# Pool-branch products made in place and spread over the attention rounds, earlier fourth and fifth weight loads, values evicted on ScalarE, and no flush before the last quarter blocks

## The chip, the cores and the metric

One Trainium2 chip, eight cores. Every core runs the same program on its own 2048 tokens (one quarter of one of the two sequences) and recomputes the first half of the block for the 512 tokens before them, since attention looks back 8 chunks of 64. The cores exchange nothing. The time is the device time of the slowest core in microseconds (us), taken as the median of several runs.

Engines, as the profile names them: PE is TensorE (PEld its weight loads), DVE is VectorE, ACT is ScalarE, POOL is GpSimd, SP is SyncE. All work in order, each through its own list of instructions.

## The reference

One layer on x of shape (2, 8192, 1024), float32, with eight heads of 64:

```python
x = x + 0.5 * swiglu(rmsnorm(x, ffn1_norm), w_gate1, w_up1, w_down1)      # 1024 -> 2816 -> 1024
h = rmsnorm(x, mix_norm)
u = h @ w_in                            # pool channels 512 | q 512 | k 512 | v 512
y_pool = pool_mixer(u_pool, pool_w, pool_scale) @ w_branch_pool
y_attn = chunk_attention(q, k, v, rel_bias) @ w_branch_attn
gates  = sigmoid(h @ w_gate + b_gate)
x = x + (gates_A * y_pool + gates_B * y_attn) @ w_out
x = x + 0.5 * swiglu(rmsnorm(x, ffn2_norm), w_gate2, w_up2, w_down2)
out = rmsnorm(x, final_norm)
```

`pool_mixer` takes, for four groups of 128 channels, the trailing mean over 2, 4, 8 or 16 tokens less the token itself, multiplies each group by its own 128x128 matrix and scales each channel. `chunk_attention` lets each chunk of 64 queries see its own chunk and the 8 before it.

## The kernel before, in words

Activations lie transposed: channels on the 128 partitions, tokens along the free axis. The residual `xs` holds 1024 tokens in float32 as two halves of 512 (s = 0, 1), the normalised input `hs` the same in bf16. Tokens pass in three macro tiles: H (the 512 tokens before the core's own, only as far as keys, values and the last 16 pool channels), then A and B of 1024 tokens each. For A and B the order is FFN 1, `w_in_phase`, `attention`, `gates_phase`, `w_out_phase`, FFN 2.

**Weights** come through a ring of 5 slots, 1 MB of bf16 each (read from DRAM as float32 and cast on the way), by `load_slot` (lines 345 to 356). The transfers are issued by POOL in program order; each waits until the matmuls on the slot's last content are done. At the very start all slots are free, so the order of transfers is held by added waits: slot 1 behind the second of the four pairs of x blocks of the first half of tokens (`B_x[2][0]`), and slots 4 and 5 behind `B_x[6][1]`, the last pair of the second half (line 354). The four pairs of the second half are issued on SP once slot 1 has landed (lines 325 to 328). PE then works through the first five slots for half 0 (`ffn_up` with head=5), 32 matmuls of 512 columns per slot, and after that through the same five for half 1.

**Deferred work.** `tick()` (line 358) is called after most groups of matmuls. It runs what is due in the list `late` (mostly the matmuls with a block of ones that add up the squares of a norm), and then one item of `spread` or `side_work`. `take_sq` gives one of three buffers for squares and forces out what in `late` still reads it.

**w_in_phase** makes the pool channels (`up32`), keys, values and queries. `in_v` (line 730) computes 128 tokens of values in one PSUM bank; two DVE copies (lines 741, 743) put even and odd heads into `Vt` and one ACT copy writes the ones between them (line 746), which make the sum of the softmax. The sliding means (`pooling`, line 800) are `side_work` on DVE, and leave their result in `MX`.

**attention** (line 901) has 40 units: 2 halves x 4 pairs of heads x 5 key groups. A unit is `issue_S` (score matmuls into two of banks 0 to 3, a DVE add of the bias, an ACT exponential into one of four buffers), `issue_zero` (a DVE memset for some units) and `issue_PV` (products with the values and with the ones, into banks 4 and 5). After every fifth unit ACT does a logarithm and an exponential (lines 972, 974), DVE the product (line 976). The loop at line 989 goes in rounds of five units, written out by hand; `issue_PV(i)` comes about three units after `issue_S(i)`, and `d(k)` puts k of 64 chunks of gate matmuls between (line 874, 4 chunks to a group in bank 6 or 7, evicted by DVE at line 880), so that PE has work while ACT and DVE are on the scores. All is in program order on each engine, so a matmul that waits holds up what is behind it.

**The pool product** `pool_w` (line 841) is one matmul of 512 columns from `MX` (group g, half s), and an ACT eviction with the channel scale to `YP`. `YP` is the same memory as the queries `Q` (line 239), so all eight are issued in the last round and behind it, when the queries are no longer needed (lines 1013 to 1036). They take the two banks of the gate chunks in turn. `gates_phase` follows (line 1040): for each of 8 blocks m and 2 halves three groups, B (8 matmuls on `hs`), P (4 on `YP`) and T (4 on `ATT`, the attention's output), in a rotation of banks 0 to 4, then two sigmoids on ACT and three DVE operations, which use `vw`, in the memory of `MX`.

**The end.** In the last `ffn_down` the last three blocks m of half 1 are done in two quarters of 256 columns (`end_quarter`, line 626). Ahead of them `while late: tick()` (lines 677 and 678) runs out all deferred work, the last matmuls of the norm of half 0 among it.

Of the kernel before, what the change touches and what calls it, by code (L numbers as in the profile page):

```python
# [6 lines left out]
F32 = mybir.dt.float32  # L7
BF16 = mybir.dt.bfloat16
AF = mybir.ActivationFunctionType
# [14 lines left out]
RING_SLOTS = 5  # L24
# [153 lines left out]
def handoff(src, dst):  # L178
    for d in dst:
        for s in src:  # L180
            d.r.extend(s.r)
            if s.w is not None:
                d.r.append(s.w)

def build_nc():
# [10 lines left out]
    P = Prog()  # L196
    es = contextlib.ExitStack()
    with es:
# [37 lines left out]
        up32 = areg[:, 0:8320].bitcast(F32).rearrange("p (g t) -> p g t", g=4)  # L236
        MX = areg[:, 8320:12416].rearrange("p (c t) -> p c t", c=4)
        Q = areg[:, 12416:16512].rearrange("p (c t) -> p c t", c=4)
        YP = Q
        ATT = areg[:, 16512:20608].rearrange("p (c t) -> p c t", c=4)  # L240
        vw = areg[:, 8320:12416].bitcast(F32).rearrange("p (k t) -> p k t", k=4)

        def za_off(m):
            return 20608 + m * 2048 if m < 4 else (m - 4) * 2048
# [52 lines left out]
        def flat(ll):  # L297
            return [b for l in ll for b in l]
# [6 lines left out]
        late = []  # L305
# [3 lines left out]
        def nxt(kind, n):  # L309
            i = rot[kind]  # L310
            rot[kind] = (i + 1) % n
            return i

        def bank_ap(b, n=512, off=0):
            return ps[:, b * 512 + off: b * 512 + off + n]
# [29 lines left out]
        def load_slot(name):  # L345
            o, n = SLOT_OFF[name]
            i = nxt("ring", RING_SLOTS)
            nslot[0] += 1
            if nslot[0] == 1:
                h = n // 2  # L350
                P.op("pool", dma_fn(ring[:, i, 0:h], wst[:, o:o + h]), reads=[B_x[2][0]], writes=[B_head], dma="ringh")
                P.op("pool", dma_fn(ring[:, i, h:n], wst[:, o + h:o + n]), writes=[B_ring[i]], dma=f"ring{i}")
            else:
                extra = [B_x[6][1]] if 4 <= nslot[0] <= RING_SLOTS else []
                P.op("pool", dma_fn(ring[:, i, 0:n], wst[:, o:o + n]), reads=extra, writes=[B_ring[i]], dma=f"ring{i}")
            return i

        def tick():
            due = [x for x in late if x[0] <= 1]
            late[:] = [(n - 1, fn) for n, fn in late if n > 1]  # L360
            for _, fn in due:
                fn()
            if spread:
                spread.pop(0)()
            elif side_work:
                side_work.pop(0)()
# [301 lines left out]
        def ffn_down(f, subs, feeds, end=None):  # L668
            tail = 3 if len(subs) == 2 else 0
            for m in range(8 - tail):  # L670
                sl = load_slot(f"DN{f}_{m}")
                for s in subs:
                    dn(m, s, sl, feeds[s])
            last = [(m, load_slot(f"DN{f}_{m}")) for m in range(8 - tail, 8)]
            for s in subs:
                if s == 1 and end is not None:
                    while late:
                        tick()
                    for m in range(8):
                        for q in range(2):  # L680
                            B_xq[m][q].w = B_x[m][1].w
                            B_xq[m][q].r = list(B_x[m][1].r)
                    handoff([B_rtmp[1]], B_rq)
                    for q in range(2):
                        end_quarter(q, last, end)
                    continue
                for m, sl in last:
                    dn(m, s, sl, feeds[s])
# [41 lines left out]
        def in_v(mt, s, tb, sl):  # L730
            full = mt["full"]
            vs = (mt["blk0"] + s * 4 + tb) % KT_BLOCKS
            b = nxt("bank", NBANK)
            t0 = s * 512 + tb * 128
            mm_group(bank_ap(b),
                     [(hs[:, kc, t0:t0 + 128] if full else hh[:, kc, tb * 128:(tb + 1) * 128],
                       ring[:, sl, kc * 512:(kc + 1) * 512]) for kc in range(8)],
                     [(B_h[kc][s] if full else B_hh[kc]) for kc in range(8)] + [B_ring[sl]], b)
            vview = Vt[:, vs, :].rearrange("p (a c) -> p a c", c=192)
            bview = bank_ap(b).rearrange("p (a e d) -> p a e d", a=4, e=2)  # L740
            P.op("dve", (lambda e: e.tensor_copy(out=vview[:, :, 0:64], in_=bview[:, :, 0, :])),
                 reads=[B_bank[b]], writes=[B_v[vs]])
            P.op("dve", (lambda e: e.tensor_copy(out=vview[:, :, 128:192], in_=bview[:, :, 1, :])),
                 reads=[B_bank[b]], writes=[B_v[vs]])
            src = ones64 if full else hflagt
            P.op("act", (lambda e: e.activation(
                out=vview[:, :, 64:128], in_=src.unsqueeze(1).to_broadcast([128, 4, 64]), func=AF.Copy)),
                reads=[B_cc], writes=[B_v[vs]])
            tick()
# [91 lines left out]
        def pool_w(sl, g, s, b):  # L841
            cols = slice(s * 512, (s + 1) * 512)
            mm_group(bank_ap(b), [(ring[:, sl, g * 128:(g + 1) * 128], MX[:, g, cols])],
                     [B_mx[g], B_ring[sl]], b)
            P.op("act", (lambda e: e.activation(out=YP[:, g, cols], in_=bank_ap(b), func=AF.Identity,  # L845
                                                scale=cvt[:, C_PS + g:C_PS + g + 1])),
                 reads=[B_bank[b], B_const], writes=[B_yp[g][s]])

        UNITS = [([(-1, 0, 4)], (0, 128, 128), True),
# [51 lines left out]
        def attention(mt):  # L901
# [80 lines left out]
            def d(k):  # L982
                for _ in range(k):
                    if dense:
                        dense.pop(0)()

            n = len(units)
            slw = None
            for i in range(0, n, 5):
                last = i == n - 5  # L990
                if not i:
                    d(1)
                issue_S(i)
                tick()
                if i:
                    issue_zero(i - 1)
                    d(1)
                    issue_PV(i - 2)
                    issue_PV(i - 1)
                issue_S(i + 1)  # L1000
                issue_zero(i)
                tick()
                d(2)
                issue_S(i + 2)
                if divide:
                    divide.pop(0)()
                issue_zero(i + 1)
                d(5 if last else 4)
                issue_PV(i)
                issue_S(i + 3)  # L1010
                issue_zero(i + 2)
                tick()
                if last:
                    slw = load_slot("PW")
                    for g in range(3):
                        handoff(B_q[g], B_yp[g])
                    for g in range(2):
                        pool_w(slw, g, 0, DB[nxt("dense", 2)])
                d(1)
                issue_PV(i + 1)  # L1020
                issue_S(i + 4)
                issue_zero(i + 3)
                if last:
                    for s, g in ((0, 2), (1, 0)):
                        pool_w(slw, g, s, DB[nxt("dense", 2)])
                    handoff(B_q[3], B_yp[3])
                issue_PV(i + 2)
                tick()
            issue_zero(n - 1)
            pool_w(slw, 3, 0, DB[nxt("dense", 2)])  # L1030
            issue_PV(n - 2)
            pool_w(slw, 1, 1, DB[nxt("dense", 2)])
            pool_w(slw, 2, 1, DB[nxt("dense", 2)])
            issue_PV(n - 1)
            divide.pop(0)()
            pool_w(slw, 3, 1, DB[nxt("dense", 2)])
            rot["bank"] = 0
            assert not dense

        def gates_phase(mt):  # L1040
            handoff(B_mx, B_vw)
            for mq in range(4):
                sl = load_slot(f"GB{mq}")
                for m in (2 * mq, 2 * mq + 1):
                    for s in range(2):
                        cols = slice(s * 512, (s + 1) * 512)
                        o = (m % 2) * 2048
                        bB, bP, bT = (nxt("bank", NBANK) for _ in range(3))
                        mm_group(bank_ap(bB), [(ring[:, sl, o + kc * 128:o + (kc + 1) * 128], hs[:, kc, cols])
                                               for kc in range(8)],  # L1050
                                 [B_h[kc][s] for kc in range(8)] + [B_ring[sl]], bB)
                        mm_group(bank_ap(bP), [(ring[:, sl, o + 1024 + kc * 128:o + 1024 + (kc + 1) * 128],
                                                YP[:, kc, cols]) for kc in range(4)],
                                 [B_yp[g][s] for g in range(4)] + [B_ring[sl]], bP)
# [84 lines left out]
        for mt in (mtA, mtB):  # L1139
# [5 lines left out]
            drain()  # L1145
            handoff(flat(B_a) + B_xp, mixer_bufs)
            w_in_phase(mt)
            attention(mt)
            gates_phase(mt)
            to_h3 = lambda s: spread_xs(s, G3, 2)  # L1150
            w_out_phase([fed_norm(s, [2, 1], to_h3, False) for s in range(2)])
            drain()
# [96 lines left out]
```

How the kernel before makes its waits and increments, by code:

```python
        def emit(engname, eng, tail=None):  # L1191
            for fn, waits, ev, is_dma in P.ops[engname]:
                for k, v in waits:
                    eng.wait_ge(sems[k], v)
                ins = fn(eng)
                ins.then_inc(sems[ev[0]], 16 if is_dma else 1)
            if tail is not None:
                tail(eng)
# [4 lines left out]
                def tail(e):  # L1203
                    for k in P.cnt:
                        if k.startswith("st"):
                            e.wait_ge(sems[k], P.cnt[k])
```

## Time and profile before

| | |
|---|---|
| median of 3 runs | 1532.52 us (1531.72 to 1532.82) |
| the profiled execution | 1532.62 us |
| its span on the slowest core (core 6) | 1531.1 us |
| spans of the eight cores | 1524.2 to 1531.1 us |
| PE busy | 1479.2 us, 97% of the span |
| DVE, ACT, POOL busy | 556.8, 453.8, 66.6 us |
| granted TensorE clock, mean of each core | 0.994 to 0.997 |

The span is from the first to the last instruction of core 6; 1.5 us of the execution's time lie outside it. All rows are of core 6 where no other core is named. Times in a timeline are us from the span's start. "[0.21 <-ACT Pt L935]" is idle time of the engine just before the instruction and what ended it. A granted clock of 1.00 is 2.4 GHz, one of 0.50 is 1.2 GHz.

### The profile page before, as it was taken

Reading aid. Unit: us, or ns where it says so; the run is one execution under the profiler, and the core shown is the slowest. Engines: PE = TensorE matmul, PEld = TensorE weight load, DVE = VectorE, ACT = ScalarE, POOL = GpSimd, SP = SyncE. Lnnn points to the kernel's source line nnn. Section 1 sums busy time; section 2 is a strip of 40 time slices with the busy share of each in tenths; the row PEclk is TensorE's granted clock in tenths of the full one; section 3 lists DMA queues with packets and bytes.
Section 4 is the critical chain, followed back from the end, with each engine's and each line's share of the span. In section 5 each row is a group of like instructions: output and inputs, shape, how many; then the busy total and the mean of one; then the engine's idle time right before and its main releaser. Section 6 shows DMA issues by size and latency. Waiting matters only on the chain.

```text
span 1531.1 us, 20557 instructions; the slowest of 8 cores (1524.2 to 1531.1 us)
## 1 busy us (share of the span) xinstructions
PE 1479.2 (97%) x7474; PEld 672.8 (44%) x7598; DVE 556.8 (36%) x912; ACT 453.8 (30%) x676; POOL 66.6 (4%) x129
## 2 busy tenths in 40 slices
PE   6799999999999999999999999999999999999997
PEld 2244444444444444444444444444444444444444
DVE  2223234312366565323145322123466555211124
ACT  3212211211337733312222311111347634111112
POOL 0000000000000000000000000000000000000000
PEclk9899999999999999999999999999999999999999
DMA  8573245998741243643263983344531433442323
GB/s 193 144 133 61 48 76 88 185 182 143 134 77 37 57 79 60 138 83 57 48 131 73 187 217 65 57 76 80 90 56 29 84 71 68 83 75 48 63 49 110
DMA packets 32482, 142.89 MB, mean 93 GB/s; under 512 B 2816, under 2 KB 5248, under 8 KB 21888
## 3 DMA queue, kind: packets, MB, share of 16 engines
q0 software_dynamic: 18000, 115.09, 42.8%
q1 hardware_dynamic: 14384, 26.48, 5.3%
q8 instruction: 63, 1.03, 0.3%
q14 instruction: 35, 0.29, 0.1%
HBM read 248.25 MB, written 8.39 MB: 168 GB/s over the span
## 4 chain that ended last, share of the span: by engine, by line
PE 89%; DVE 3%; DMA 3%; ACT 2%; issue 2%; SPq 0%; DVEq 0%; ACTq 0%; POOL 0%; POOLq 0%
PE ps L400 77%; PE ps L388 4%; PE ps L874 3%; DMA xs<-xT 2%; PE ps L961 1%; DMA ring<-wst 1%; PE ps L923 1%; DVE hs L505 1%; DVE ps L931 1%; PE ps L456 1%; PE ps L433 1%; ACT Pt L935 1%; ACT ftmp L935 0%; DVE xs L657 0%; ACT L499 0%
## 5 line engine op out<-in xcount | busy, mean ns | idle before, releaser
L400 PE MATMUL ps<-hs,ring 128*128 128x512 bf16 x3598 | 803.5, 381 | 11.1 <-DMA ring<-wst 7.2
L400 PEld LDWEIGHTS ps<-hs,ring 128*128 128x128 bf16 x3672 | 360.5, 98 | 444.6 <-issue 15.4
L400 PE MATMUL ps<-areg,ring 128*128 128x512 bf16 (+1 forms) x1963 | 431.6, 372 | 6.3 <-ACT areg L845 3.9
L585 DVE TENSOR_TENSOR areg<-ftmp,ps 128x512 bf16<-128x512 f32 x198 | 135.9, 688 | 528.1 <-PE ps L400 501.0
L400 PEld LDWEIGHTS ps<-areg,ring 128*128 128x128 bf16 x2004 | 196.1, 98 | 226.6 <-issue 7.3
L583 ACT ACTIVATE ftmp<-ps 128x512 f32<-128x512 f32 x198 | 118.2, 597 | 521.7 <-PE ps L400 498.2
L318 POOL DMA_DIRECT2D ring<-wst x125 | 66.4, 532 | 1404.1 <-PE ps L400 1037.8
L599 DVE SCALAR_TENSOR_TENSOR xs<-ps,xs 128x512 f32<-128x512 f32 x69 | 47.6, 691 | 165.5 <-PE ps L400 136.8
L445 ACT ACTIVATE sqt<-xs 128x512 bf16<-128x512 f32 x56 | 35.3, 630 | 217.1 <-DVE xs L599 217.1
L505 DVE SCALAR_TENSOR_TENSOR hs<-xs,cvt,rtmp 128x512 bf16<-128x512 f32 x80 | 54.6, 746 | 36.4 <-ACT rtmp L501 36.4
L874 PE MATMUL ps<-hs,ring 128*64 128x512 bf16 x512 | 67.1, 385 | 0.0
L931 DVE TENSOR_TENSOR ps<-ps,biasT 128x512 f32<-128x512 f32 (+1 forms) x80 | 47.0, 589 | 51.6 <-PE ps L923 51.2
L422 ACT ACTIVATE sqt<-xs 128x512 bf16<-128x512 f32 x53 | 32.2, 626 | 71.0 <-DVE xs L1087 40.6
L935 ACT ACTIVATE Pt<-ps 128x1024 bf16<-128x1024 f32 x40 | 40.7, 1021 | 18.7 <-DVE ps L931 17.2
L935 ACT ACTIVATE ftmp<-ps 128x1024 bf16<-128x1024 f32 x40 | 40.7, 1021 | 17.3 <-DVE ps L931 15.5
L388 PE MATMUL ps<-areg,ring 128*128 128x512 bf16 x202 | 45.2, 379 | 0.2
L460 DVE TENSOR_TENSOR ftmp<-ftmp,sqt 128x512 f32<-128x512 f32 x45 | 31.0, 691 | 31.0 <-ACT sqt L445 30.8
L388 PE MATMUL ps<-hs,ring 128*128 128x512 bf16 x134 | 35.1, 396 | 7.3 <-DVE hs L505 7.2
L1062 ACT ACTIVATE ftmp<-ps,cvt 128x512 f32<-128x512 f32 x32 | 21.9, 686 | 61.0 <-PE ps L400 60.5
L874 PEld LDWEIGHTS ps<-hs,ring 128*64 128x64 bf16 x512 | 23.7, 109 | 27.7 <-issue 14.2
L923 PE MATMUL ps<-areg,Kt 64*128 64x384 bf16 (+3 forms) x256 | 31.1, 301 | 4.5 <-ACT Pt L935 2.2
L1067 DVE TENSOR_TENSOR areg<-ftmp,ps 128x512 f32<-128x512 f32 x32 | 22.0, 688 | 35.0 <-ACT ftmp L1062 29.8
(85 smaller groups left out, 621.6 us busy)
## 6 DMA issues: line engine op xcount, KB each, us to landing
ring<-wst POOLq DMA_DIRECT2D x81, 1024.0 KB, 8.4
ring<-wst POOLq DMA_DIRECT2D x40, 704.0 KB, 6.1
xs<-xT SPq DMA_DIRECT2D x3, 2048.0 KB, 23.3
outT<-xs SPq DMA_DIRECT2D x12, 512.0 KB, 22.9
areg<-xT SPq DMA_DIRECT2D x3, 1536.0 KB, 10.5
xs<-xT SPq DMA_DIRECT2D x8, 512.0 KB, 11.6
outT<-xs SPq DMA_DIRECT2D x8, 256.0 KB, 2.2
ring<-wst POOLq DMA_DIRECT2D x2, 512.0 KB, 9.3
```

Source lines behind the costliest of these rows:

```text
L318: return lambda e: e.dma_start(out=out, in_=in_)
L388: ins = t.matmul(out_ap, l, r, start=(i == 0), stop=(i == n - 1))
L400: ins = t.matmul(out_ap, l, r, start=(i == 0), stop=(i == n - 1))
L445: P.op("act", (lambda e: e.activation(out=sqt[:, qi, :], in_=src, func=AF.Square)), reads=[sbuf], writes=[B_sq[qi]])
L505: P.op("dve", (lambda e: e.scalar_tensor_tensor(out=dst, in0=src, scalar=cvt[:, gcol + kc:gcol + kc + 1], in1=rtmp[:, r * 512:(r + 1) * 51 ...
L583: P.op("act", (lambda e, bg=bg, ti=ti: e.activation(out=ftmp[:, ti, :], in_=bank_ap(bg), func=AF.Silu)), reads=[B_bank[bg]], writes=[B_tmp ...
L585: P.op("dve", (lambda e, bu=bu, ti=ti, j=j: e.tensor_tensor(out=a_ap(j, s), in0=ftmp[:, ti, :], in1=bank_ap(bu), op=ALU.mult)), reads=[B_t ...
L599: P.op("dve", (lambda e: e.scalar_tensor_tensor(out=xs[:, m, cols], in0=bank_ap(b), scalar=0.5, in1=xs[:, m, cols], op0=ALU.mult, op1=ALU. ...
L874: ins = t.matmul(ps[64 * e:64 * e + 64, b * 512:(b + 1) * 512], ring[:, sl[0], w0:w0 + 64], hs[:, kc, cols], start=(kc == 0), stop=(kc == 7))
L923: ins = t.matmul(bank_ap(b0 + e, n, pc), Kt[64 * e:64 * e + 64, p, col:col + 128], Q[64 * e:64 * e + 64, p, ql:ql + n], start=True, stop=True)
L931: P.op("dve", (lambda e: e.tensor_tensor(out=near, in0=near, in1=biasT[:, 2 * p:2 * p + 2, t0:t0 + nn], op=ALU.add)), reads=[B_bias], writ ...
L935: P.op("act", (lambda e: e.activation(out=P_aps[pi], in_=both, func=AF.Exp)), reads=[B_bank[b0], B_bank[b0 + 1]], writes=[B_P[pi]])
```

## The change

Five edits. (1) `YP` now lies in the memory of `MX`, so a pool product overwrites its own input, and `vw` goes to the memory of the queries. (2) The slot "PW" is loaded ahead of the attention's rounds, and one `pool_w` is issued at the head of each round but the first, with an eighth at the end of the round that starts at unit 25. The last two `issue_PV` and the last division are handed to `gates_phase`, which issues them around its first group B. (3) The fourth slot waits for the second pair of the second half of tokens, the fifth slot for the third. (4) The values are evicted by one ACT operation in place of two on DVE. (5) The flush ahead of the last quarters is gone.

```diff
-        YP = Q
+        YP = MX
...
-        vw = areg[:, 8320:12416].bitcast(F32).rearrange("p (k t) -> p k t", k=4)
+        vw = areg[:, 12416:16512].bitcast(F32).rearrange("p (k t) -> p k t", k=4)
...
-                extra = [B_x[6][1]] if 4 <= nslot[0] <= RING_SLOTS else []
+                extra = {4: [B_x[2][1]], 5: [B_x[4][1]]}.get(nslot[0], [])
...
                 if s == 1 and end is not None:
-                    while late:
-                        tick()
...
+            vheads = Vt[:, vs, :].rearrange("p (a t d) -> p a t d", t=3, d=64)[:, :, 0:3:2, :]
-            P.op("dve", (lambda e: e.tensor_copy(out=vview[:, :, 0:64], in_=bview[:, :, 0, :])),
-                 reads=[B_bank[b]], writes=[B_v[vs]])
-            P.op("dve", (lambda e: e.tensor_copy(out=vview[:, :, 128:192], in_=bview[:, :, 1, :])),
+            P.op("act", (lambda e: e.activation(out=vheads, in_=bview, func=AF.Copy)),
                  reads=[B_bank[b]], writes=[B_v[vs]])
...
-                 reads=[B_bank[b], B_const], writes=[B_yp[g][s]])
+                 reads=[B_bank[b], B_const], writes=[B_mx[g], B_yp[g][s]])
...
-            slw = None
+            slw = load_slot("PW")
+            pw = [(g, s) for g in range(4) for s in range(2)]
+
+            def pool_one():
+                if pw:
+                    g, s = pw.pop(0)
+                    pool_w(slw, g, s, DB[nxt("dense", 2)])
             for i in range(0, n, 5):
-                last = i == n - 5
                 if not i:
                     d(1)
+                else:
+                    pool_one()
                 issue_S(i)
...
-                d(5 if last else 4)
+                d(4)
...
-                if last:
-                    slw = load_slot("PW")
-                    for g in range(3):
-                        handoff(B_q[g], B_yp[g])
-                    for g in range(2):
-                        pool_w(slw, g, 0, DB[nxt("dense", 2)])
                 d(1)
                 issue_PV(i + 1)
                 issue_S(i + 4)
                 issue_zero(i + 3)
-                if last:
-                    for s, g in ((0, 2), (1, 0)):
-                        pool_w(slw, g, s, DB[nxt("dense", 2)])
-                    handoff(B_q[3], B_yp[3])
                 issue_PV(i + 2)
                 tick()
+                if i == 25:
+                    pool_one()
+            assert not dense and not pw
             issue_zero(n - 1)
-            pool_w(slw, 3, 0, DB[nxt("dense", 2)])
-            issue_PV(n - 2)
-            pool_w(slw, 1, 1, DB[nxt("dense", 2)])
-            pool_w(slw, 2, 1, DB[nxt("dense", 2)])
-            issue_PV(n - 1)
-            divide.pop(0)()
-            pool_w(slw, 3, 1, DB[nxt("dense", 2)])
             rot["bank"] = 0
-            assert not dense
-
-        def gates_phase(mt):
-            handoff(B_mx, B_vw)
+
+            def before_end():
+                issue_PV(n - 2)
+
+            def end():
+                issue_PV(n - 1)
+                divide.pop(0)()
+            return before_end, end
+
+        def gates_phase(mt, ends):
+            handoff(flat(B_q), B_vw)
+            ends = list(ends)
...
                         bB, bP, bT = (nxt("bank", NBANK) for _ in range(3))
+                        if ends:
+                            ends.pop(0)()
                         mm_group(bank_ap(bB), ...
+                        if ends:
+                            ends.pop(0)()
                         mm_group(bank_ap(bP), ...
...
-            attention(mt)
-            gates_phase(mt)
+            gates_phase(mt, attention(mt))
```

## Rows read from the trace of the kernel before

**Rows 1.** Spans and mean granted clock of two cores.

```profile
core 4: 1524.2 us, clock 0.997
...
core 6: 1531.1 us, clock 0.994
```

**Rows 2.** Waits of PE, core 6: us in total, times, longest.

```profile
PE ps L400 <- DMA ring<-wst: 7.2, 1, 7.2
...
PE ps L400 <- ACT areg L845: 3.9, 6, 1.2
PE ps L923 <- ACT Pt L935: 2.2, 9, 0.6
...
PE ps L923 <- ACT ftmp L935: 1.3, 6, 0.2
```

**Rows 3.** Chain of waits, core 6, from the start: start us, us, what.

```profile
20.40 0.58 SPq L318
...
21.69 16.92 DMA xs<-xT
...
39.14 10.89 DMA ring<-wst
...
50.17 6.13 PE ps L400 x16
```

**Rows 4.** Transfers issued in 20.42 to 20.95 us: the second pair, us to landing.

```profile
xs<-xT SPq DMA_DIRECT2D x1, 512.0 KB, 15.6
```

**Rows 5.** Timeline at the same place on cores 4, 1 and 7.

```profile
45.56 3.61 PE L400 MATMUL ps<-hs,ring 128*128 128x512 bf16 x16 [2.87 <-DMA ring<-wst]
...
45.56 5.30 PE L400 MATMUL ps<-hs,ring 128*128 128x512 bf16 x16 [4.04 <-DMA ring<-wst]
...
45.19 6.43 PE L400 MATMUL ps<-hs,ring 128*128 128x512 bf16 x16 [3.15 <-DMA ring<-wst]
```

**Rows 6.** Timeline of attention A around the start of a round.

```profile
486.29 0.63 PE L961 MATMUL ps<-Pt,Vt 128*64 128x384 bf16 x8
487.13 0.39 PE L923 MATMUL ps<-areg,Kt 64*128 64x512 bf16 x2 [0.21 <-ACT ftmp L935]
...
490.42 0.39 PE L923 MATMUL ps<-areg,Kt 64*128 64x384 bf16 x4
...
487.13 0.17 DVE L943 MEMSET ftmp<- 64x128 bf16 x1 [0.22 <-ACT ftmp L935]
...
488.26 1.02 ACT L935 ACTIVATE Pt<-ps 128x1024 bf16<-128x1024 f32 x1 [0.17 <-ACT ftmp L935]
```

**Rows 7.** One whole round: busy us of PE, PEld, DVE, ACT, POOL; clock, DMA.

```profile
478.76:487.13 8.37, 8.12 (x81) 3.53 (x82) 5.26 (x12) 6.23 (x8) 0.53 (x1) 1.00 0.01 3
```

**Rows 8.** Timeline of the last round of attention A.

```profile
521.59 0.38 PE L400 MATMUL ps<-areg,ring 128*128 128x512 bf16 x1 [1.21 <-ACT areg L845]
...
522.17 0.38 PE L400 MATMUL ps<-areg,ring 128*128 128x512 bf16 x1 [0.20 <-ACT areg L845]
522.47 0.47 PEld L961 LDWEIGHTS ps<-Pt,Vt 128*64 128x64 bf16 x8 [0.24 <-issue]
```

**Rows 9.** Groups by line and shape: busy, mean ns, idle before.

```profile
L845 ACT ACTIVATE areg<-ps,cvt 128x512 bf16<-128x512 f32 x16 | 10.3, 690 | 0.5 <-PE ps L400 0.4
...
L717 ACT ACTIVATE areg<-ps 128x512 f32<-128x512 f32 x16 | 9.5, 596 | 13.3 <-PE ps L400 10.4 <-PE ps L388 2.8
...
L746 ACT ACTIVATE Vt<-cct 128x256 bf16<-128x256 f32 x20 | 8.3, 416 | 31.1 <-DVE Vt L743 26.8 <-DVE areg L835 2.7 <-DVE tmp L831 1.6
```

**Rows 10.** POOL's weight issues in attention A.

```profile
486.15 0.53 POOL L318 DMA_DIRECT2D ring<-wst  x1 [31.35 <-PE ps L961]
518.73 0.53 POOL L318 DMA_DIRECT2D ring<-wst  x1 [32.05 <-PE ps L961]
```

**Rows 11.** Timeline of the end, at the flush.

```profile
1504.32 0.38 PE L456 MATMUL ps<-sqt,ones_bf 128*128 128x512 bf16 x1
...
1506.26 0.38 PE L456 MATMUL ps<-sqt,ones_bf 128*128 128x512 bf16 x1 [1.56 <-ACT sqt L445]
```

## The prediction

> **What bounds the kernel now.** I read the spans of the cores first, then the list of what PE waited for, then the chain of waits, and last the timelines of the few places that the first two named. The span is PE time: PE is busy for 97% of it, and no edit here takes a matmul away or adds one. So a gain can only be idle PE time, or time at the lower clock. The slowest core ends 6.9 us behind the fastest at a slightly lower mean clock [rows 1], so something happens to some cores and not to others. The list of waits shows where the idle time is that the edits can reach [rows 2]: 7.2 us for one weight transfer, 3.9 us of matmuls on the evictions of the pool product, and 3.5 us in 15 short waits of score matmuls for an exponential. The first of them comes at the start. In the chain [rows 3] the second half of tokens lands at 38.6, then the fourth slot is issued at 39.14 and lands at 50.0, and the 16 matmuls behind it take 6.13 us, where core 4 takes 3.61 for the same 16 [rows 5]. A change within 0.2% (3.1 us) of before can't be told from none; that is the bound of the chances below.
>
> **Start (edit 3).** The second pair was issued at 20.40 and took 15.6 us [rows 3, 4], so it landed at 36.0, 2.6 us ahead of the last pair at 38.6. The fourth slot will be issued 2.6 us earlier. The fifth slot, issued right behind it before, now waits for the third pair, which lands between the two; a little less of it shares the queue with the fourth, which I put at 0.2 us. The stall of PE shrinks from 7.2 to some 4.4 us. That is still long: cores 1, 4 and 7 stalled for 4.04, 2.87 and 3.15 us, and their next 16 matmuls took 5.30, 3.61 and 6.43 us [rows 5], so a stall of this length costs 0 to 2.8 us of clock, with no order by length. Core 6 pays 2.5 now, and of four slow cores the worst sets the end, so I count only 0.3 for the clock. Start: 2.6 + 0.2 + 0.3 = 3.1 us. The upper end has the clock stay high, 3.1 + 2.4 = 5.5. The lower end has the two last pairs and the fourth slot share the DMA engines so that the early issue buys almost nothing, 0.5. I stay near the top of "issue moved, landing moved", since the last pairs landed within 2.6 us and a slot takes 10.89 us from issue to landing: most of it lies behind them. The last pair may land later; it is not read before jobs that come after the stall.
> The Trainium skill, on the page "DMA: Bandwidth & Descriptors" (Anatomy of one DMA), fits a transfer from GpSimd as 2.0 us plus its bytes over 436 GB/s, 4.4 us for 1 MB. By that figure the slot would land before PE wants it, and the start would give the stall and the clock, 9.7 us. The 10.89 us of the row speaks against it, and the row decides.
>
> **Rounds of attention (edits 1 and 2).** In a round the score matmuls of its first unit wait 0.21 us for the exponential that frees their bank [rows 6]; the round is 8.37 us, of which PE is busy 8.12 and ACT 6.23 [rows 7]. The pool product goes exactly into that wait. By its spacing in the last round (522.17 to 522.47 [rows 8]) it takes 0.30 us of PE, with the change of tile shape. ACT gets one eviction of 0.69 us more [rows 9], 6.92 of 8.37 us. It stands in front of the exponential at 488.26, which ended at 489.28; the score matmuls that need its bank come at 490.42 [rows 6], so 0.7 us of delay fits into 1.1. Where two products meet (end of round 25, head of round 30) the delay is 1.3 us; I count 0.1 for it. The division and the copy of the gate chunk on DVE move with it and have a bank's turn of slack. The bank of a product is that of the gate group before last, long evicted.
> The products are as long as before, wherever they stand. What changes is idle time, per macro tile: the waits of the last round go, 3.9 / 2 = 1.95 us; seven waits of 0.21 are filled, 1.5 us. Added is a wait ahead of the `issue_PV` that moved into `gates_phase`: the PV group before it starts at 486.29 and takes 0.63, its own exponential is done at about 487.1 and the memset of 0.17 at 487.3 [rows 6], so 0.4 us. Then 8 matmuls of group B cover the last unit. Sum 1.95 + 1.5 - 0.4 - 0.1 = 3.0 us, two tiles 6.0. Behind it the logarithm, exponential and table load stand before the sigmoid that frees bank 0, which has some 0.2 us of slack instead of 1.5; bound 0.3 us per tile. If the product costs only the 0.22 us of a matmul in a stream, it is 7.4; if 0.2 us of ACT's delay comes through in every round, 3.2.
> Edit 1 by itself costs nothing: each matmul has read its input before its eviction overwrites it, and the queries, where `vw` now lies, are done with before the first group B ends.
> Loading PW earlier puts it ahead of both gate slots on POOL's queue and holds one slot until the last round. The weight issue that came at 486.15 [rows 10] now comes at about 512, where PW is last read, and the one behind it follows at once, before its old 518.73. The first is wanted two slots (32 groups of 0.86 us, 27.6 us) after about 521, so it has over 30 us for the 11 us of the slowest transfer seen. Zero; the cost if that cover went would be a stall as at the start.
>
> **Values (edit 4).** ACT gets 0.60 us for 512 columns out of PSUM, as in the row of L717, beside the ones at 0.42 [rows 9]: 1.02 us per group of 8 matmuls, which take 1.73. At twice the time for the strided write it is 1.62, still covered. DVE is freed, but PE waited for none of these copies [rows 2], and the pooling operations are issued in the same order. Zero, bounds -0.5 to +0.5.
>
> **End (edit 5).** The matmul of 1504.32 is through after 0.22 us, and the next begins at 1506.26 [rows 11]: 1.7 us in which the quarter's 22 matmuls can now run. Taken back: the norm of half 0 starts some 1.1 us later, and its products on DVE stand before the residual additions of the quarters, so a wait of about 0.5 us moves and grows by 0.3. End: 1.4 us, bounds 0.4 and 1.9.
>
> **Sum.** 3.1 + 6.0 + 0 + 1.4 = 10.5 us, with bounds of 4 and 15. The profiled execution took 1532.6 us, 1.5 outside its span; less 10.5 it is 1522.1, and against the median of 1532.5 it is 1522.0.
>
> **Rivals.**
> *The clock stays up at the start.* The stall becomes short enough on the slow cores, as on core 4 [rows 5]. 2.4 us more: 1519.6. Against it: cores 1 and 7. Chance 0.12. The Trainium skill, page "TensorE: Matmul & The Clock Gate" (HAM oscillation), says that idle gaps of PE are what makes the clock fall. The rows agree that a stall is followed by the low clock, but core 4, with the shortest, kept it.
> *The fourth slot lands before it is wanted*, its transfer in 6.4 us instead of 10.89 once it is issued earlier: 7.2 + 2.5 at the start, 1532.5 - 9.7 - 7.4 = 1515.4. Nothing in the row speaks for it. Chance 0.02; it is what the skill's fit would give.
> *The start gives nothing* because all cores' DMA is the bound: 0.5 + 6.0 + 1.4, so 1524.6. For it: slow cores take 10.89 us for a transfer, so something is shared. Chance 0.17.
> *ACT comes through in the rounds.* The full eviction of 0.69 us in 14 rounds gives back 9.7: 1531.7, no change. Against it: 1.5 us of ACT idle per round [rows 7]. Chance 0.05.
> *Slower.* At the head of a round the product waits for its bank's eviction on DVE (taken as long as ACT's of the same size, 0.69 us [rows 9]), the scores behind it on PE wait too, and the eviction of 0.69 delays their exponential: with the product's 0.30 that is 1.68 us in 14 rounds, 23.5 us against 10.5, so 1545.5. It turns the sign from 0.75 us per round on. Against it: the bank's last eviction ends well before. Chance 0.03.
> *It doesn't do what it says*: the transfer is still held by something else in POOL's order. Nothing stands there; it is counted in the third rival.
>
> **Numbers.** Forecast 0.61; the others 0.12, 0.02, 0.17, 0.05, 0.03. Faster by over 0.2%: 0.92; within: 0.05; slower: 0.03. The range takes in the forecast with its bounds, the first and the third rival: 1518.0 to 1526.5.
>
> **What would show it.** Right: PE's wait for the transfer is 4 to 5 us on the slow cores; the waits of L400 for L845 are gone; rounds of 8.4 to 8.5 us; the wait of 1.56 us at the flush is gone, with one of 0.5 to 1 us on the squares of a quarter. Wrong: score matmuls that wait 0.5 us or more in each round, a landing of the fourth slot later than 48 us, or a stall on GB weights at about 545 us.

## The result, and the profile after

| | before | changed |
|---|---|---|
| median | 1532.82 us (7 runs) | 1527.14 us (7 runs) |
| ratio to before | | 0.9959, 95% interval 0.9945 to 0.9973 |
| profiled execution, its slowest core | 1531.1 us (core 6) | 1525.2 us (core 1) |

The change is 5.7 us faster by the medians, 6.3 by the ratio (0.0041 x 1533). The forecast was 10.5 us faster, 1522.0, with a range up to 1526.5. The direction was right, the size was 60% of the forecast, and the time lies just outside the range. The range was narrower than the bounds that the prediction gave its own sum, 4 and 15 us; a gain of 4 us would be 1528.5. Single disturbed executions, over 1.5% longer, are left out of the ratios here and below, though not of the medians, which without them are 1532.67 and 1526.86 us in this table.

Spans and clock of four cores of the changed kernel, which answer to [rows 1]:

```profile
core 1: 1525.2 us, clock 0.994
core 2: 1518.2 us, clock 0.996
...
core 6: 1517.6 us, clock 0.996
core 7: 1523.8 us, clock 0.995
```

The slowest and the fastest are still some 7 us apart, but they are other cores: core 6 was the slowest before and is the fastest now. What PE waited for on core 1, in the form of [rows 2] (L871 is the gate chunk's matmul, L958 the products with the values, L842 the eviction of the pool product):

```profile
PE ps L400 <- DMA ring<-wst: 4.2, 1, 4.2
PE ps L388 <- DVE hs L505: 3.7, 7, 0.9
PE ps L643 <- ACT sqt L638: 3.6, 2, 2.6
...
PE ps L871 <- ACT areg L842: 2.1, 2, 1.0
PE ps L958 <- DVE ftmp L940: 1.1, 2, 0.5
```

The wait for the fourth slot is 4.2 us, within the 4 to 5 forecast. The 3.9 us of matmuls behind the pool product's eviction and nearly all the short waits of the score matmuls are gone. Three rows are new or larger. Gate chunks wait 2.1 us for the pool product's eviction. PV matmuls wait 1.1 us for a memset, twice 0.53. The matmuls on the squares of a quarter (L643) wait 3.6 us where they waited 1.9 before. These are the two waits of the end in the kernel before, core 6; together they were 3.5 us, so what the flush cost PE (L456) has only moved:

```profile
PE ps L643 <- ACT sqt L638: 1.9, 2, 1.4
PE ps L456 <- ACT sqt L445: 1.6, 1, 1.6
```

The end of the timeline on core 1, to be set beside [rows 11]:

```profile
1496.37 0.69 DVE L599 SCALAR_TENSOR_TENSOR xs<-ps,xs 128x512 f32<-128x512 f32 x1 [4.49 <-PE ps L400]
...
1504.99 0.27 PE L643 MATMUL ps<-sqt,ones_bf 128*128 128x256 bf16 x1 [0.99 <-ACT sqt L638]
...
1509.76 3.26 DVE L657 SCALAR_TENSOR_TENSOR xs<-xs,cvt,rtmp 128x256 f32<-128x256 f32 x8 [1.54 <-ACT rtmp L654]
...
1510.74 11.17 SPq L318 DMA_DIRECT2D outT<-xs  x12
...
1512.93 1.41 DVE L505 SCALAR_TENSOR_TENSOR xs<-xs,cvt,rtmp 128x512 f32<-128x512 f32 x2
1514.26 0.75 DVE L634 SCALAR_TENSOR_TENSOR xs<-ps,xs 128x256 f32<-128x256 f32 x2
...
1515.33 0.60 PE L643 MATMUL ps<-sqt,ones_bf 128*128 128x256 bf16 x2 [2.63 <-ACT sqt L638]
...
1517.12 3.25 DVE L657 SCALAR_TENSOR_TENSOR xs<-xs,cvt,rtmp 128x256 f32<-128x256 f32 x8 [2.12 <-ACT rtmp L654]
```

The same lines of the kernel before, core 6, which the rows ahead of the prediction leave out:

```profile
1504.59 0.69 DVE L599 SCALAR_TENSOR_TENSOR xs<-ps,xs 128x512 f32<-128x512 f32 x1 [4.49 <-PE ps L400]
...
1511.04 17.95 SPq L318 DMA_DIRECT2D outT<-xs  x12
...
1523.50 0.60 PE L643 MATMUL ps<-sqt,ones_bf 128*128 128x256 bf16 x2 [1.36 <-ACT sqt L638]
...
1525.29 3.25 DVE L657 SCALAR_TENSOR_TENSOR xs<-xs,cvt,rtmp 128x256 f32<-128x256 f32 x8 [2.12 <-ACT rtmp L654]
```

L599 is the last full block's residual addition, ahead of the place of the flush. I cut the end at this line and at the start of the last eight L657. From the first cut to the second it was 1525.29 - 1504.59 = 20.70 us before and is 1517.12 - 1496.37 = 20.75 now: nothing gained. From the end of the last L657 to the end of the span it was 1531.1 - 1528.54 = 2.56 us and is 1525.2 - 1520.37 = 4.83. So the end as a whole, which was to gain 1.4 us, lost 2.3. The SP line shows what changed: the 12 stores began 6.45 us after L599 before (1511.04), and begin 14.4 us after it now (1510.74). The order of SP's instructions in the two kernels says why, as a difference of the two lists (plain text, with "-" for before; 128x2x256 is a pair of blocks of a quarter, 128x2x512 of a half; the first two lines still belong to macro tile A, the 128x2x512 of the fourth line are half 0 of B):

```
 L318 DMA outT<-xs 128x2x512 x4
 L318 DMA xs<-xT 128x8x512
+L318 DMA outT<-xs 128x2x256 x4
 L318 DMA outT<-xs 128x2x512 x4
-L318 DMA outT<-xs 128x2x256 x8
+L318 DMA outT<-xs 128x2x256 x4
```

Without the flush the job that issues the last products and the stores of half 0 comes out one `tick` later, behind the norm of quarter 0. The 2 MB of half 0 stand behind the four stores of quarter 0 on SP, and the stores of quarter 1 behind both. The last stores took 4.3 us from issue to landing, by the DMA issues of the changed kernel's last stretch:

```profile
outT<-xs SPq DMA_DIRECT2D x2, 256.0 KB, 4.3
```

The same view of the kernel before has 2.2:

```profile
outT<-xs SPq DMA_DIRECT2D x4, 256.0 KB, 2.2
```

The attention of macro tile A, from its first gate chunk to the first group P behind it, is 71.31 us (451.10 to 522.41), where it was 74.12 (453.66 to 527.78, the end of the first group B). That is 2.81 us for a forecast of 3.0. Its middle rounds are as long as before (8.37 us [rows 7]), but not the two around the pair of products. The starts of rounds 25, 30 and 35, and what is in the last of them:

```profile
492.97 0.39 PE L920 MATMUL ps<-areg,Kt 64*128 64x512 bf16 x2
...
501.01 0.61 PE L400 MATMUL ps<-areg,ring 128*128 128x512 bf16 x2
...
501.55 0.39 PE L920 MATMUL ps<-areg,Kt 64*128 64x512 bf16 x2
...
502.14 1.26 ACT L842 ACTIVATE areg<-ps,cvt 128x512 bf16<-128x512 f32 x2
...
502.97 0.62 PE L871 MATMUL ps<-hs,ring 128*64 128x512 bf16 x4 [1.03 <-ACT areg L842]
...
510.82 0.39 PE L920 MATMUL ps<-areg,Kt 64*128 64x512 bf16 x2
```

The round before is 8.36 us (484.61 to 492.97); the round of 25 is 8.58, the round of 30 is 9.27. Two products in a row take both banks, and the gate chunk behind them must wait until ACT has evicted the first.

### The profile page after: what moved, and what is told of

It is laid out like the page before. It is cut to its first block, busy times and chain, and to the rows that moved or that the text cites. A ratio compares the mean times of both kernels' runs of the same rounds, so it can differ in the third digit from the quotient of the medians.

```text
span 1525.2 us, 20633 instructions; the slowest of 8 cores (1517.6 to 1525.2 us)
## 1 busy us (share of the span) xinstructions
PE 1485.1 (97%) x7598; PEld 672.3 (44%) x7598; DVE 541.1 (35%) x872; ACT 463.0 (30%) x696; POOL 66.3 (4%) x129
## 4 chain that ended last, share of the span: by engine, by line
PE 93%; DMA 3%; DVE 2%; ACT 1%; issue 1%; DVEq 0%; SPq 0%; POOL 0%; ACTq 0%; POOLq 0%
PE ps L400 79%; PE ps L388 5%; PE ps L871 4%; PE ps L958 2%; PE ps L920 2%; DMA xs<-xT 1%; DMA ring<-wst 1%; DVE hs L505 1%; PE ps L456 1%; PE ps L433 1%; DVE xs L657 0%; ACT L499 0%; DVE ftmp L460 0%; DVE xs L505 0%; ACT rtmp L499 0%
## 5 line engine op out<-in xcount | busy, mean ns | idle before, releaser
L599 DVE SCALAR_TENSOR_TENSOR xs<-ps,xs 128x512 f32<-128x512 f32 x69 | 47.6, 691 | 165.8 <-PE ps L400 139.5
L871 PE MATMUL ps<-hs,ring 128*64 128x512 bf16 x512 | 67.4, 385 | 2.1 <-ACT areg L842 2.1
L871 PEld LDWEIGHTS ps<-hs,ring 128*64 128x64 bf16 x512 | 23.6, 109 | 29.9 <-issue 16.7
```

Of the source, the lines that this page charges most:

```text
L599: P.op("dve", (lambda e: e.scalar_tensor_tensor(out=xs[:, m, cols], in0=bank_ap(b), scalar=0.5, in1=xs[:, m, cols], op0=ALU.mult, op1=ALU. ...
L871: ins = t.matmul(ps[64 * e:64 * e + 64, b * 512:(b + 1) * 512], ring[:, sl[0], w0:w0 + 64], hs[:, kc, cols], start=(kc == 0), stop=(kc == 7))
```

## The experiments

The theory so far: start -3.0, attention -2.8 per tile, values 0, end +2.3, in sum -6.3, as measured. It holds to about half a us: by the first gate chunk (453.66 before, 451.10 now) the profiled cores are only 2.6 us apart, and their spans differ by 5.9. The rivals differ by experiment and stand in the expectations. Ratios are to the kernel before, run on the same chip in turn; a ratio's interval is 0.0009 to 0.0015 wide to each side (up to 2.3 us). The changed kernel was not run beside its variants, so a difference from it by the ratios is uncertain by some 3 us (an estimate: two such intervals combined); smaller ones rest on the cuts of the timeline.

**One part each.** Edit 3 alone:

```diff
-                extra = [B_x[6][1]] if 4 <= nslot[0] <= RING_SLOTS else []
+                extra = {4: [B_x[2][1]], 5: [B_x[4][1]]}.get(nslot[0], [])
```

> Before with edit 3 alone (fourth slot behind the second pair, fifth behind the third). Theory: the parts add up, and this one is worth 3 us on the slowest core (PE's stall on the transfer 4 to 5 us in place of 7.2): 1529.5 to 1530. Rival: the gain is given back because the loads of fast and slow cores share something, so that the slowest core stays where it was: 1532 to 1533.

Measured 1531.0 us, ratio 0.9982 (0.9972 to 0.9991): 2.8 us faster. PE's wait on its slowest core is 4.6 us:

```profile
PE ps L400 <- DMA ring<-wst: 4.6, 1, 4.6
```

The theory holds: a gain of nothing is outside the interval, which runs from 1.4 to 4.3 us. The four longest waits for the slot were 7.5 us on average before (cores 0, 3, 5, 6) and are 4.9 here (cores 0, 2, 4, 7). The forecast term was 3.1.

Edits 1 and 2 alone (the other three taken out of the changed kernel):

> Before with edits 1 and 2 alone (products in place and one per round, last two units inside the gates phase). Theory: 2.8 us per macro tile, 5.6 in all: 1527.0. The wait of gate chunks on the product's eviction, 1.03 us per tile where two products meet, is in it. Rival: the extra evictions on ACT cost more in the rounds than the trace of one core shows, and the gain is under 4 us: above 1528.5.

Measured 1528.39 us, ratio 0.9960 (0.9946 to 0.9974): 6.1 us faster, 0.5 more than expected and close to the forecast's 6.0. The wait of 2.1 us of gate chunks is there too.

Edit 5 alone:

```diff
-                    while late:
-                        tick()
```

> Before with edit 5 alone (no flush). Theory: it costs 2.3 us, 1534.8, since the stores of half 0 come to stand behind those of the first quarter on SP's queue and land 2.3 us later behind the last instruction of DVE, while the chain of DVE up to there is as long as before. Rival (my prediction): it gains 1.4 us, 1531.1, and the late landing in the changed kernel came from something else.

Measured 1535.89 us, ratio 1.0014 (1.0005 to 1.0024): 2.1 us slower. On core 3 the cuts give 1526.09 - 1505.23 = 20.86 us and 1534.4 - 1529.35 = 5.05 us, the pattern of the changed kernel:

```profile
1505.23 0.69 DVE L599 SCALAR_TENSOR_TENSOR xs<-ps,xs 128x512 f32<-128x512 f32 x1 [4.49 <-PE ps L400]
...
1519.60 11.36 SPq L318 DMA_DIRECT2D outT<-xs  x12
...
1526.09 3.26 DVE L657 SCALAR_TENSOR_TENSOR xs<-xs,cvt,rtmp 128x256 f32<-128x256 f32 x8 [2.22 <-ACT rtmp L654]
```

My prediction of a gain of 1.4 falls. The edit alone makes the kernel slower.

Edit 4 alone:

```diff
-            P.op("dve", (lambda e: e.tensor_copy(out=vview[:, :, 0:64], in_=bview[:, :, 0, :])), ...
-            P.op("dve", (lambda e: e.tensor_copy(out=vview[:, :, 128:192], in_=bview[:, :, 1, :])), ...
+            P.op("act", (lambda e: e.activation(out=vheads, in_=bview, func=AF.Copy)), ...
```

> Before with edit 4 alone (values evicted by one ACT operation). Theory: no difference, within 0.5 us of before, since PE waited for none of the copies and ACT has 0.7 us to spare per group. Rival: DVE freed in that stage starts the attention earlier, 1 us or more faster.

Measured 1533.5 us, ratio 1.0002 (0.9992 to 1.0011). No difference, as forecast. In the changed kernel's timeline the strided eviction takes 0.60 us, no more than a plain one, and ACT idles 0.62 us per group:

```profile
427.10 0.60 ACT L740 ACTIVATE Vt<-ps 128x512 bf16<-128x512 f32 x1 [0.62 <-PE ps L400]
427.79 0.42 ACT L743 ACTIVATE Vt<-cct 128x256 bf16<-128x256 f32 x1
```

The four parts add up to -2.8 - 6.1 + 0.3 + 2.1 = -6.5 us, for -6.3 measured together.

**The end.** The changed kernel with the flush put back:

> The changed kernel with the flush put back. Theory: 2.3 us faster than the changed kernel, about 1524.8; in the trace the time from the last full block's residual addition (L599) to the end of the span is 26.5 us, as before, in place of 28.8. Rival: 1.4 us slower, 1528.5.

Measured 1525.19 us, ratio 0.9944 (0.9931 to 0.9956), 2.3 us below the changed kernel by the ratios, less than their uncertainty. On core 5 the cuts are 1517.49 - 1496.79 = 20.70 and 1523.3 - 1520.74 = 2.56 us, both those of before: the flush alone brings the 2.3 us back.

Next, no flush, but what is left of half 0 is issued ahead of the norm of quarter 0:

```diff
                 def finish():
+                    drain()
                     ra = rtmp[:, t0:t0 + 256]
```

> The changed kernel with one line more: what is left of the deferred products and stores of half 0 is issued ahead of the norm of quarter 0. It moves the stores of half 0 on SP's queue ahead of those of the quarter and touches nothing on PE. Theory (the loss at the end is the order of the stores): from the last L657 to the end of the span 2.6 us, as before, in place of 4.8; 2.2 us faster than the changed kernel, 1525. Rival (the loss is the amount written so late, whatever its order, or the chain on DVE): no gain, 1527.

Measured 1523.79 us, ratio 0.9940 (0.9926 to 0.9954): 2.9 us below the changed kernel. It is more than expected, and the timeline of core 5 says why (its lines lie one further down, L658 is the L657 of the others):

```profile
1496.83 0.69 DVE L599 SCALAR_TENSOR_TENSOR xs<-ps,xs 128x512 f32<-128x512 f32 x1 [4.49 <-PE ps L400]
...
1504.56 15.39 SPq L318 DMA_DIRECT2D outT<-xs  x12
...
1508.60 1.41 DVE L505 SCALAR_TENSOR_TENSOR xs<-xs,cvt,rtmp 128x512 f32<-128x512 f32 x2
...
1510.22 3.26 DVE L658 SCALAR_TENSOR_TENSOR xs<-xs,cvt,rtmp 128x256 f32<-128x256 f32 x8 [0.22 <-ACT rtmp L655]
1510.49 0.27 PE L643 MATMUL ps<-sqt,ones_bf 128*128 128x256 bf16 x1
1510.60 2.56 PE L400 MATMUL ps<-areg,ring 128*128 128x256 bf16 x22
1513.40 0.74 DVE L634 SCALAR_TENSOR_TENSOR xs<-ps,xs 128x256 f32<-128x256 f32 x2
...
1514.46 0.60 PE L643 MATMUL ps<-sqt,ones_bf 128*128 128x256 bf16 x2 [1.30 <-ACT sqt L638]
...
1516.26 3.25 DVE L658 SCALAR_TENSOR_TENSOR xs<-xs,cvt,rtmp 128x256 f32<-128x256 f32 x8 [2.11 <-ACT rtmp L655]
```

The stores begin 7.7 us after L599, and the stretch behind the last product is 1522.0 - 1519.51 = 2.49 us: the 2.3 us were the order of the stores. The first cut is 1516.26 - 1496.83 = 19.43 us, 1.3 shorter than in either kernel. The two last products of half 0 now run at 1508.60, while DVE would wait for the norm of the quarter, and no longer at 1512.93, between the quarter's products and the residual additions that PE waits for. The rival, that the amount written late is what costs, is out: the same stores are written, in another order. So two queues had got the wrong order, SP's and DVE's. With both mended, taking the flush away is worth 1.3 us by the cuts (20.70 with the flush, 19.43 without), near the 1.4 of the forecast; the ratios, 0.9944 and 0.9940, are too close to show it.

The products of quarter 0 given out in pairs:

```diff
-                    for kc in range(8):
-                        ...
+                    if q == 0:
+                        spread.extend([lambda k=k: (one(k), one(k + 1)) for k in range(0, 8, 2)])
+                    else:
+                        drain()
+                        for kc in range(8):
+                            one(kc)
                 put_late(qi, 2, ones_mm)
                 tick()
+                if q and spread:
+                    spread.pop(0)()
```

> The changed kernel with the eight products of quarter 0 given out in pairs, two deferred jobs after each block of quarter 1, so that the residual additions of the second quarter don't stand behind 3.25 us of products on DVE, and the stores of half 0 go ahead of those of the quarter. Theory: the store order gives 2.2 us as in e6_after_drained, and PE's wait of 2.6 us for the squares becomes about 1.1 us: 3.7 us faster than the changed kernel, 1523.4. Rival: the chain is the same length because DVE is the bound of the whole end, and only the store order counts: 1525.

Measured 1523.62 us, ratio 0.9939 (0.9926 to 0.9952), 3.1 us below the changed kernel. The last wait on the squares is 1.09 us, as expected, yet the first cut is 18.98 us (core 2), only 0.45 shorter than with the one added line. Most of what I had put on the pairs came with the order alone.

**The pair of products.**

```diff
-                if i == 25:
+                if i == n - 5:
                     pool_one()
```

> The changed kernel with the eighth pool product at the end of the last round in place of the end of the round of unit 25. Theory: two products in a row take both banks of the gate chunks, and the next chunk waits 1.03 us for the first eviction; without it the round of unit 30 takes 8.44 us in place of 9.27, and in the last round the product stands in a wait of 0.53 us: 0.8 us per tile, 1.7 us faster than the changed kernel, 1525.4. Rival: the wait only moves, to the end of the last round or into the first group of the gates phase: no gain.

Measured 1525.05 us, ratio 0.9948 (0.9934 to 0.9962): 1.7 us below the changed kernel by the ratios, again less than their uncertainty. On core 1 attention A takes 521.80 - 451.63 = 70.17 us in place of 71.31, so 1.14 us per tile, 2.3 in all. The wait of the chunks is gone, and the product fills most of the wait for the memset, which shrinks from 0.53 to 0.20 us. First the changed kernel, then this one:

```profile
519.46 0.63 PE L958 MATMUL ps<-ftmp,Vt 128*64 128x256 bf16 x8 [0.53 <-DVE ftmp L940]
...
518.26 0.39 PE L400 MATMUL ps<-areg,ring 128*128 128x512 bf16 x1
518.85 0.63 PE L958 MATMUL ps<-ftmp,Vt 128*64 128x256 bf16 x8 [0.20 <-DVE ftmp L940]
```

**Together, and the start again.** Both mends in the changed kernel:

> The changed kernel with both mends: the eighth product moved (as in e7_after_eighth_moved) and the products of quarter 0 in pairs with the stores of half 0 ahead (as in e8_after_pairs). Theory: they lie in different stages and add up, 2.1 and 3.5 us below the changed kernel's 1527.1: 1521.5. Rival: the slowest core's start decides and swallows a part: 1523.

Measured 1520.55 us, ratio 0.9917 (0.9904 to 0.9929): 12.7 us faster than before and 6.4 than the changed kernel. It beats both expectations. The cuts agree: the end is 18.98 and 2.59 us on core 5, 4.0 less than in the changed kernel, and the attention's 2.3 us come on top.

The same with the two slots one pair of tokens earlier:

```diff
-                extra = {4: [B_x[2][1]], 5: [B_x[4][1]]}.get(nslot[0], [])
+                extra = {4: [B_x[0][1]], 5: [B_x[2][1]]}.get(nslot[0], [])
```

> As e9_best, with the fourth slot behind the first pair of the second half of tokens and the fifth behind the second. The first pair landed 1.8 us before the second in the kernel before. Theory (issue moved, landing moved): PE's stall on the slow cores shrinks from 4 to 5 us to about 3, some 1.5 us faster than e9_best: 1520. Rival (DMA is the bound now): the slot shares the engines with the remaining pairs and lands where it did: as e9_best.

Measured 1520.22 us, ratio 0.9912 (0.9897 to 0.9926): the same within the noise. On core 1 the fourth slot is issued at 35.41 us, 1.1 us earlier than on the slowest core of e9_best (36.54), and PE takes up its matmuls at 47.23 in place of 47.33:

```profile
35.41 0.53 POOL L318 DMA_DIRECT2D ring<-wst  x1 [23.70 <-DMA xs<-xT]
...
47.23 5.30 PE L400 MATMUL ps<-hs,ring 128*128 128x512 bf16 x16 [4.43 <-DMA ring<-wst]
```

The same on core 5 of e9_best:

```profile
47.33 6.29 PE L400 MATMUL ps<-hs,ring 128*128 128x512 bf16 x16 [3.91 <-DMA ring<-wst]
```

Over the four cores with the long stall in each of the two traces (1, 3, 5, 7 here, 0, 2, 5, 6 there) the issue is 1.5 us earlier on average, PE takes the slot up 0.5 us earlier, and the stall is as long, 4.1 us for 3.9. So the rival holds in the main: an earlier issue hardly moves the landing any more, and shortens no stall.

And with no added wait (`extra = []`):

> As e9_best, with the fourth and fifth slot issued without any added wait, right behind the third. Theory: they are then served ahead of the second half of tokens or beside it and delay slots 1 to 3, which PE wants first: PE starts later or stalls on the second or third slot, slower than e9_best by 2 us or more. Rival: slots are served in the order of their issue, so the fourth slot is there in time, the tokens of half 1 still land before they are used, and the stall of 4 to 5 us goes with the low clock behind it: 1515.

Measured 1523.06 us, ratio 0.9927 (0.9913 to 0.9941), 1.5 us behind e9_best by the ratios. The two ran in turn, and no time of this kernel (1521.65 at the least) is below the longest of e9_best (1521.16). Both expectations miss. PE waits for no slot after the first, as the rival had it, so slots 1 to 3 are not late. But the second half of tokens is:

```profile
19.96 27.77 DMA xs<-xT
...
47.81 0.64 ACT sqt L422
...
49.17 5.50 PE ps L400 x16
```

This is the chain of waits of core 3, and the wait itself in its timeline is:

```profile
48.58 0.58 PE L433 MATMUL ps<-sqt,ones_bf 128*128 128x512 bf16 x1 [7.11 <-ACT sqt L422]
```

The second pair of tokens takes 27.8 us where it took 15.6 before [rows 4], ACT squares it late, and the matmuls on the squares stand in front of the fourth slot's matmuls on PE. The stall has the same place and another cause, and now every core has it, with 3.8 to 7.3 us.

## Why the prediction was right or wrong

**The step that failed** is the end: "Taken back: the norm of half 0 starts some 1.1 us later, and its products on DVE stand before the residual additions of the quarters, so a wait of about 0.5 us moves and grows by 0.3. End: 1.4 us". It is a term of -1.4 that measured +2.3 in the cuts and +2.1 by itself. I followed the norm of half 0 up to its first products and not the rest of that list of jobs. Its last job slips behind the norm of quarter 0. On DVE two products (1.41 us) then stand in front of the additions, and the last wait on the squares grew from 1.36 to 2.63 us; that cost the 1.3 us gained on PE. On SP, a queue that I did not name at all in this part, the stores of half 0 slipped behind those of quarter 0, and that cost 2.3 us at the very end (4.83 for 2.56). The one added line of e6_after_drained gives both back. The two signs that I had named for the end both came true (the wait of 1.56 us is gone, and one of 0.99 stands on the squares of a quarter), and the end still lost, because both look at PE alone. With the measured 2.3 us lost in place of 1.4 gained the sum would have been 6.8 us, 1525.7, for 6.3 measured; the other terms are off by less than the ratios can show.

**The start** was right: 2.6 us earlier issue forecast and 2.9 seen (39.14 on core 6 before, 36.25 on core 1 now), a wait of 4.2 to 5.1 us on the slow cores, a clock that falls all the same. 3.1 forecast, 2.8 measured. In the other kernels with this edit some cores wait up to 6.5 us, so 4 to 5 is the usual case and no bound. The rival in which the start gives nothing (0.5 us) is excluded by e1_start_only, where the interval begins at 1.4. For a further pair, though, its mechanism is what e10_best_pair_earlier shows in the main. The figure of the Trainium skill, page "DMA: Bandwidth & Descriptors" (Anatomy of one DMA), an estimate of 4.4 us for 1 MB, was again not met: from issue to PE's first matmul on it the slot takes 11.4 us on core 1 of the changed kernel (47.68 - 36.25). The row decides.

**The clock.** Where PE had stalled 4.20 us the next 16 matmuls took 6.08 (first row, core 1), where it had not stalled they took 3.61 (second row, core 0; both from the changed kernel's timeline):

```profile
47.68 6.08 PE L400 MATMUL ps<-hs,ring 128*128 128x512 bf16 x16 [4.20 <-DMA ring<-wst]
...
43.20 3.61 PE L400 MATMUL ps<-hs,ring 128*128 128x512 bf16 x16
```

The granted clock was 0.59 in the first stretch and 1.00 in the second; on core 6 before it was 0.58 in the 6.13 us after the stall. So the slowest core paid 2.5 us for the clock as before, and the rival in which it stays up did not occur on the core that sets the time.

**The attention** was right in sum, 6.0 forecast, 6.1 by itself and 2.81 in tile A, and wrong in two of its parts. "The bank of a product is that of the gate group before last, long evicted" is true of the product and not of the chunk behind two of them: I had put 0.1 us there, and moving the product gave 1.14. The wait ahead of the moved `issue_PV` was put at 0.4 and is 0.53. On the other side the rounds gave more than I had counted. I expected 8.4 to 8.5 us for a round with one product, the product's 0.30 less the wait of 0.21 that it fills; it measured 8.36, as long as before. That is 0.09 us in each of seven rounds, an estimate of 0.6 per tile, and makes up for more than half of the two misses (0.9 for the chunk, 0.1 for the `issue_PV`). The rest of the 2.81 us, some 0.2, no run isolates. So the sum of 6.0 was met in part by luck. In rounds with one product ACT's delay came through nowhere, so the fourth rival and the slower one fell.

**Values, queues, slots**: no effect, as forecast. POOL issued the two gate slots from 511.43 us on (1.05 us for both), by 512 as forecast, and no GB weights were waited for. One reading here was wrong without harm: the 11 us are not the slowest transfer seen, as the second and third slot took 19.9 us (their median) from issue to landing in the kernel before; that too is less than the 30 us and more that there were.

## What to carry to other kernels

A deferred job list (here `late` and `spread`) is part of the order of every queue that its jobs feed. When a flush goes, list for DVE and for the store queue what is now issued behind what, down to the last instruction of the program; near the end the order of stores is on the path. Where work is put into a gap that uses rotating banks, check the next user of the bank too, not only the work that is moved.

## What was not expected of the hardware

Which cores are slow at the start is no property of the core: waits for the fourth slot of 7 to 8 us were on cores 0, 3, 5 and 6 in the kernel before, and those of 4 to 5 us on cores 1, 3, 4 and 7 in the changed one, with the others at 0 to 2.7. In every execution profiled with added waits some cores had a wait of over 4 us, also when the slot was issued earlier. What they share, and why it takes turns, was not settled by these runs.

An ACT eviction of 512 columns out of PSUM into four pairs of runs of 64 with gaps took 0.60 us, as a plain one [rows 9].
